# Encoder step on 8 cores: more products on ones at the start, x blocks in pairs, head 1's keys from high parts first, row copies ahead of roundings

**Profile.** One profiled execution on the slowest core, in us unless ns is written; L12 is line 12 of the kernel. 1 busy time (PEld: TensorE's weight loads), 2 busy tenths in 40 slices (PEclk: granted clock), 3 DMA queues, 4 the chain that ended last, 5 costly groups with the idle time before them and its releaser, 6 DMA issues.

```text
span 553.2 us, 11948 instructions; the slowest of 8 cores (550.5 to 553.2 us)
## 1 busy us (share of the span) xinstructions
PE 535.9 (97%) x3713; PEld 478.8 (87%) x3713; DVE 425.8 (77%) x735; ACT 353.7 (64%) x637; POOL 148.6 (27%) x270
## 2 busy tenths in 40 slices
PE   7999999999999999999999999999998989999995
PEld 6999999999999999999999999999977645565652
DVE  3867836797896749999999995178676668988994
ACT  5666733553456667776667764277566699988874
POOL 2000600422300324555555540021360001423321
PEclk8999999999999999999999999999999999999998
DMA  7956532202130898554555444565669999999801
GB/s 191 325 178 198 171 109 77 77 1 78 49 116 30 244 330 294 163 185 160 187 158 187 140 160 148 171 210 174 192 181 290 294 313 333 329 330 334 303 2 31
DMA packets 30926, 102.92 MB, mean 186 GB/s; under 512 B 3814, under 2 KB 6298, under 8 KB 30864
## 3 DMA queue, kind: packets, MB, share of 16 engines
q1 hardware_dynamic: 29744, 100.52, 56.8%
q0 software_dynamic: 656, 1.29, 1.0%
q10 hardware_dynamic: 464, 0.35, 0.3%
HBM read 100.30 MB, written 1.95 MB: 185 GB/s over the span
## 4 chain that ended last, share of the span: by engine, by line
PE 84%; ACT 4%; DVE 4%; issue 3%; DMA 2%; SPq 2%; ACTq 0%; DVEq 0%
PE ps L516 35%; PE ps L1291 12%; PE ps L687 9%; PE ps L1933 6%; PE ps L1962 5%; PE ps L1229 3%; PE ps L1929 2%; DVE w_lo L498 2%; PE ps L1466 2%; ACT w_hi L489 2%; DMA w_raw<-in_w_tiles 2%; PE ps L728 1%; PE ps L758 1%; SPq L535 1%; PE ps L705 1%
## 5 line engine op out<-in xcount | busy, mean ns | idle before, releaser
L498 DVE TENSOR_TENSOR w_lo<-w_raw,w_hi 128x1024 fp32r<-128x1024 f32 (+1 forms) x173 | 204.9, 1214 | 13.1 <-ACT w_hi L489 12.9
L489 ACT ACTIVATE w_hi<-w_raw 128x1024 fp32r<-128x1024 f32 (+1 forms) x173 | 173.3, 1036 | 9.2 <-PE ps L516 4.7
L516 PE MATMUL ps<-x_act_hi,w_hi 128*128 128x274 f32 x488 | 142.8, 293 | 1.0 <-DVE x_act_lo L1360 1.0
L516 PE MATMUL ps<-x_act_lo,w_hi 128*128 128x274 f32 x488 | 141.7, 290 | 0.0
L516 PE MATMUL ps<-x_act_hi,w_lo 128*128 128x274 f32 x488 | 141.5, 290 | 0.0
L516 PEld LDWEIGHTS ps<-x_act_hi,w_hi 128*128 128x128 f32 x488 | 92.0, 188 | 1.3 <-issue 1.1
L516 PEld LDWEIGHTS ps<-x_act_lo,w_hi 128*128 128x128 f32 x488 | 92.5, 190 | 0.1
L516 PEld LDWEIGHTS ps<-x_act_hi,w_lo 128*128 128x128 f32 x488 | 92.1, 189 | 0.0
L1291 PE MATMUL ps<-gated_hi,w_hi 128*128 128x274 f32 x176 | 51.0, 290 | 0.0
L1291 PE MATMUL ps<-gated_lo,w_hi 128*128 128x274 f32 x176 | 51.0, 290 | 0.0
L1291 PE MATMUL ps<-gated_hi,w_lo 128*128 128x274 f32 x176 | 51.0, 290 | 0.0
(11 more groups left out here) (332 smaller groups left out, 1184.7 us busy)
## 6 DMA issues: line engine op xcount, KB each, us to landing
w_raw<-in_w_tiles SPq DMA_DIRECT2D x176, 512.0 KB, 6.6
w_raw<-in_w_tiles SPq DMA_DIRECT2D x8, 384.0 KB, 3.2
x_act<-in_x_act SPq DMA_DIRECT2D x8, 137.0 KB, 4.4
x_hist<-in_x_hist SPq DMA_DIRECT2D x6, 127.0 KB, 6.8
consts<-in_consts SPq DMA_DIRECT2D x1, 731.0 KB, 11.7
sample_state<-in_state_gla SPq DMA_DIRECT2D x1, 512.0 KB, 6.3
out_gla_p<-prompt_state_new SPq DMA_DIRECT2D x1, 512.0 KB, 3.2
out_gla_s<-sample_state_new SPq DMA_DIRECT2D x1, 512.0 KB, 3.8
```

What stands on the lines that cost most here:

```text
L489: act.activation(WH[HSLOT[m]][:, 0:width(m)], WRAW[SLOT[m]][:, 0:width(m)], ACT.Copy).then_inc(w_hi, 1)
L498: v.tensor_tensor(WL[SLOT[m]][:, 0:w], WRAW[SLOT[m]][:, 0:w], f32(WH[HSLOT[m]][:, 0:w]), ALU.subtract)\
L516: mm = pe.matmul(out, w[SLOT[n] if w is WL else HSLOT[n]][:, c], x[:, k, cols], start=k == 0 and a == 0, stop=k == KT - 1 and a == 2)
```

**Timings so far.**

- median of 3 runs: 555.08 us
- the profiled execution: its own time: 554.84 us
- its span, slowest core (all 8): 553.2 us (550.5 to 553.2)
- TensorE busy: 535.9 us, 97% of the span
- VectorE, ScalarE busy: 425.8 us, 353.7 us
- TensorE's waits that the trace names, longest first: 1.8, 1.4, 1.4, 1.0, 0.6 us

**Reference program.**

```python
def gla_mixer(h, s0, w_in, w_g2, b_g2, g_onorm, w_out):
    p = h @ w_in
    q, k, v, r, gl = jnp.split(p, [...], axis=-1)
    log_a = jax.nn.log_sigmoid((gl @ w_g2 + b_g2)) / GLA_TAU
    ...

def conv_ffn(h, buf, w_up, conv_w, conv_b, w_down):
    u = h @ w_up                                   # 1024 -> 2 * 2816
    ue = jnp.concatenate([buf, u], axis=1)
    c = sum(ue[:, j:j + T] * conv_w[j] for j in range(3)) + conv_b
    g, val = jnp.split(c, 2, axis=-1)
    return (jax.nn.silu(g) * val) @ w_down, ue[:, -2:]

for layer in range(2):
    x = x + mixer(rmsnorm(x, norm_mix[layer]))     # gla_mixer, then window attention
    x = x + conv_ffn(rmsnorm(x, norm_ffn[layer]))
```

**Patch.** It touches four places. At the start five and four products on ones stand behind blocks 0 and 1, where there were two and two. x blocks 4 and 5, and 6 and 7, come in one transfer each for x_act and for x_hist, and ScalarE's wait for them is on the first block of the pair. Head 1's keys on the history part begin with the sixteen products that need high parts only, then wait for the low parts; the product for the statistics moves from between the two parts to the middle of the second. In the last feed-forward block the row copy of chunk 0 comes ahead of three roundings, and that of chunk 1 ahead of chunk 0's SiLU and one rounding.

```diff
--- before.py
+++ after.py
@@ -531,9 +531,9 @@
             sp.dma_start(GIN[:, :, :], A["w_gl"]).then_inc(s_gl, 16)
             sp.dma_start(X[:, 1, :], A["x_act"][:, 1, :]).then_inc(s_x[1], 16)
             load_tiles(sp, 0, 1)
-            for i in range(2, KT):
-                sp.dma_start(X[:, i, :], A["x_act"][:, i, :]).then_inc(s_x[i], 16)
-                sp.dma_start(XF[:, i, :], A["x_hist"][:, i, :]).then_inc(s_x[i], 16)
+            for i, n in ((2, 1), (3, 1), (4, 2), (6, 2)):
+                sp.dma_start(X[:, i:i + n, :], A["x_act"][:, i:i + n, :]).then_inc(s_x[i], 16)
+                sp.dma_start(XF[:, i:i + n, :], A["x_hist"][:, i:i + n, :]).then_inc(s_x[i], 16)
             load_tiles(sp, 1, 2)
             sp.dma_start(G2[:, :], A["g2"]).then_inc(s_con, 16)
             sp.dma_start(CON[:, :], A["consts"]).then_inc(s_con, 16)
@@ -589,7 +589,7 @@
             AHEAD = 2
             for k in range(AHEAD):
                 first_gate(k)
-                warm_up(2)
+                warm_up(5 - k)
             for k in range(KT):
                 mm = first_keys(k)
                 if k + AHEAD < KT - 1:
@@ -611,9 +611,17 @@
                 two_parts(F_K[h], T_K + h)
 
             out = [PS[:, 2 * pair(F_K[1]) + p, 0:part_n(p)] for p in range(2)]
-            fm(pe, T_K + 1, out[0], XFH, XFL, ALL)
+            hi, lo = WH[HSLOT[T_K + 1]], WL[SLOT[T_K + 1]]
+            pe.wait_ge(w_hi, PARTS_COUNT[T_K + 1])
+            for k in range(KT):
+                for x in (XFH, XFL):
+                    pe.matmul(out[0], hi[:, 128 * k:128 * k + 128], x[:, k, :], start=k == 0 and x is XFH, stop=False)
+            wait_tile(pe, T_K + 1)
+            for k in range(KT):
+                pe.matmul(out[0], lo[:, 128 * k:128 * k + 128], XFH[:, k, :], start=False, stop=k == KT - 1)
+            fm(pe, T_K + 1, out[1], XH, XL, ALL, range(KT // 2))
             statistics()
-            fm(pe, T_K + 1, out[1], XH, XL, ALL).then_inc(front_full, 1)
+            fm(pe, T_K + 1, out[1], XH, XL, ALL, range(KT // 2, KT)).then_inc(front_full, 1)
             later_keys(2)
             pe.wait_ge(low_lo, 1)
             for h in range(H):
@@ -777,7 +785,7 @@
             act.wait_ge(s_gl, 16)
             act.activation(gate_part(GH[:, :], 0, GHIGH), gate_copies(GHIGH), ACT.Copy).then_inc(xh0, 1)
             for k in range(KT):
-                act.wait_ge(s_x[k], 32)
+                act.wait_ge(s_x[k if k < 4 else k - k % 2], 32)
                 c = VEC["mix0"] + k
                 act.activation(XFH[:, k, :], XF[:, k, :], ACT.Copy, scale=NW[:, c:c + 1])
                 act.activation(XH[:, k, :], X[:, k, :], ACT.Copy, scale=NW[:, c:c + 1]).then_inc(xh0, 1)
@@ -1995,11 +2003,12 @@
             for i in range(NCH + 2):
                 if 3 <= i <= NCH:
                     first_tap(act, i - 1)
-                round_to(act, ahead(i, (12, 10, 11)[min(i, 2)]))
+                if i:
+                    round_to(act, ahead(i, (12, 10, 11)[min(i, 2)]))
                 if 1 <= i <= 2:
                     first_tap(act, i - 1)
 
-                early = i == 1 or i >= NCH - 1
+                early = i >= NCH - 1
                 if i and early:
                     ffn1_silu(act, i)
                 if i < NCH:
@@ -2009,6 +2018,8 @@
                     if i >= 2:
                         act.wait_ge(t_full, i - 1)
                     act.activation(US[i % 2][:, :], PS[0:N1, UB[i % 2], :], ACT.Copy, scale=RT[:, 2:3]).then_inc(u_rows, 1)
+                if i == 0:
+                    round_to(act, ahead(i, 12))
                 if 1 <= i <= NCH:
                     c = i - 1
                     if not early:
```

**Effect.** Run time stayed within half a per cent, up by 0.3%.

The changed kernel took 556.47 us (median of 22 runs) against 554.95 us (22 runs of the kernel before beside them). The ratio is 1.003, 95% interval 1.002 to 1.004: slower by 0.3%, about 1.5 us, where 554.2 us had been forecast. The ratios, and the means of the cores further on, leave disturbed runs out (two of the 22 of each kernel here), which the medians do not.

What follows compares the result with a forecast made beforehand. TensorE, busy 97% of the span, and the operands it waits for were taken as the bound. Front 0.6 + 0.3 = 0.9 us, last stage 0: 555.1 - 0.9 = 554.2 us, range 552.8 to 555.5.

Steps and rivals of the forecast that it cites:

- a gain of 0.9 us: Start: 0.6 us from head 1's keys beginning earlier plus 0.3 us from products on ones holding the clock.
- the danger: Start: TensorE may wait for x blocks 4 to 7, now in pairs, so 0.3 us of 0.8 is counted.
- the clock's 0.8 us gain: Start, 12 to 14 us: more products on ones may hold the clock; eight more products at full clock, some 0.8 us.
- The 0.6 us counted for the keys: Start: head 1's keys waited 0.60 us for low parts; from high parts they begin about 0.6 us earlier.
- the 1.44 us saved: Last stage: the transposes' 1.44 us wait for ScalarE's row copy goes away, but is expected back at once.
- brings 0, perhaps a loss of 0.1 us: Last stage: wait at chunk 2's third tile grows from 0.28 to about 1.8 us, so this part gains nothing.
- The way to the other side: Start: pairs arrive later, TensorE idles 1 us more before block 6, clock falls again, 0.4 us more; ends at 555.9 us.

Runs made afterwards that it cites:

- the start alone: The changed kernel with row copies and SiLU of the last stage put back where they stood before; 555.55 us against 555.28 us for the kernel before, ratio 1.0013.

**Why the prediction was wrong.**

The forecast was 554.2 us, 0.9 us faster; the kernel became 0.3% slower (556.47 against 554.95 us, interval of the ratio 1.002 to 1.004). There are two causes, of like size as far as the intervals tell. Blocks of x in pairs delayed everything at the start (the pairs alone: ratio 1.0014, interval 1.0006 to 1.0023), and the last stage's reordered copies let TensorE's clock fall (they alone: ratio 1.0015, interval 1.0004 to 1.0027). Against the forecast the start missed by more: a gain of 0.9 us was counted there, and the start's three changes alone lost some 0.7 us (ratio 1.0013, interval 0.9994 to 1.0031); for the last stage 0 was counted, and it lost some 0.8 us. What is good in the change, the products on ones and the keys from high parts, was outweighed.

- **The pairs: the step that failed first.** The prediction named the danger, that TensorE might wait for the pairs, and then counted it as a mere cut of the clock's 0.8 us gain to 0.3 us. It looked only at when blocks were used on TensorE. But ScalarE must round each block first, and from block 4 on that takes it 1.44 us a block without a gap wherever the block is there, so most of a delay of block 4 is passed on to blocks 5, 6 and 7 and to the weight tile behind them. With the pairs alone ScalarE began block 4 at 14.98 us in place of 12.76, and block 7 at 19.49 in place of 17.63 us (means of eight cores). TensorE, busy without a break from 12 to 20 us on every core before, was idle for 0.24 to 1.33 us of it in the changed kernel (0 to 0.73 us in the execution traced of another kernel with the start of before). Taking the pairs out of the changed start brought the mean span of the cores from 552.3 to 551.1 us. That is 1.2 us, and alone the pairs cost 0.6 us; why they cost more in the changed start was not tried.
- **A pair is ready when its last byte is.** On the slowest core before, one block of x_hist took 6.8 us to land and one of x_act 4.4 us (medians); in the changed kernel a pair took 8.4 and 6.3 us, and a single block 8.0 and 5.1 us. The DMA engines were busy in both (a share of 0.94 and more over 12 to 20 us on every core), so a pair can have saved them little, and it held its first block back. The Trainium skill's "DMA: Bandwidth & Descriptors", section on why a DMA increments its semaphore by 16, says that only the full 16 means that all data have landed. The trace agrees: with the pairs ScalarE's waits for block 4, up to 3.66 us long, ended with the landing of the pair's x_hist, and block 5 was never waited for behind it.
- **Head 1's keys and the clock: near the forecast together once the pairs are gone, their shares not separated.** With single blocks, the products on ones, the keys from high parts and the moved statistics gave 0.7 us on the mean of the cores (551.8 to 551.1 us), where 0.9 us had been forecast. The clock from 12 to 14 us averaged 1.00 over the cores, 0.54 before (0.69 in another kernel with the same start as before). The 0.6 us counted for the keys was a wait of the slowest core, and only three of the eight cores had it, so on the mean of the cores that term was too large. By the slowest core's time the gain is just not certain (ratio 0.9985, interval 0.9969 to 1.0001).
- **The copy's wait came back, as forecast.** The prediction said that the 1.44 us saved would be lost further on in the last feed-forward block, at the third weight tile of chunk 2, where a wait of 0.28 us would grow to about 1.8 us. It grew to 1.87 to 1.91 us on all cores.
- **The last stage "brings 0, perhaps a loss of 0.1 us": the step that failed second.** The sum had the moved wait in it and left out the clock. The two idle stretches had been 6.6 us apart, and the clock had stayed 1.00. When they were joined into one of 1.9 us, the clock fell behind it to 0.50 (1.2 GHz of 2.4) for some 3.5 us on five cores of eight, in the changed kernel and again with this part alone. A core with the fall took 110.7 us from the stage's first up-projection product to the end, one without 109.1 us, all before about 109.4 us. The slowest core sets the time, so with five of eight hit the time nearly always has a fall in it (an estimate: two executions were traced). With six unused products in the wait the clock held, all cores took 109.0 to 109.2 us, and the whole changed kernel was at 1.0005 of the time before (0.9991 to 1.0020).
- **What would have warned.** The clock had already fallen at the start of the kernel before: on its slowest core an idle stretch of 1.79 us ended at 10.07 us, and the granted clock was 0.66 from 10 to 12 us and 0.50 from 12 to 14 us. The prediction used that fall for the start and not for the wait of 1.8 us that it forecast itself.
- **The way to the other side** that the prediction gave, at 555.9 us, was that the pairs come late and the clock falls again at the start. The first half happened. The second was seen on two cores of eight only (0.50 and 0.66 from 14 to 16 us, the other six at 1.00). The falls that cost 1.6 us each were in the last stage, which this way did not name.

The Trainium skill's "TensorE: Matmul & The Clock Gate", section "What's actually happening", says that how many matmuls run slow varies from one run of the same kernel to another. The start agrees with it: from 12 to 14 us no core was at full clock in the kernel before, and three of eight were in the execution traced of the kernel with only the last stage changed. In the last stage it was five cores of eight after the same 1.9 us.

What stays open: how the 1.5 us divide exactly. The whole change with the clock held (1.0005) came out 0.4 us below the start alone (1.0013), as a last stage of 109.1 us in place of 109.4 would have it, but their intervals overlap widely. Also open is why, when VectorE made the low parts of the tile that is waited for earlier, the wait returned as 0.53 and 1.10 us further on and the kernel stayed slower (ratio 1.0015, interval 1.0002 to 1.0028). The trace shows that ScalarE's row copy and VectorE's low parts release TensorE there; no run shortened that work. The changed kernel's mean of the cores, 552.9 us, was taken in another session than the parts' (552.3 and 552.2 us), so their sum is compared by the ratios: 1.0013 and 1.0015 give 1.0028.

**What to carry to other kernels.**

When a wait is removed, follow the engine to the next thing it needs; if that is not made earlier the idle time only moves, and two short harmless pauses can join into one that costs the clock. Before joining transfers, look at which engine takes the blocks one after another and what it does without a gap: there the first block's arrival counts, not the last's. On eight cores an event that strikes each core by chance is paid nearly every time; read it per core, not from the page of one.

**What the runs showed of the hardware.**

- One idle stretch of TensorE of 1.9 us in the midst of dense work was followed by a granted clock of 0.50 on five of eight cores, in two kernels (10 of 16 cores). Stretches of 1.44 us and 0.28 us, 6.6 us apart, were not (0 of 32 cores in four kernels), nor were 0.53 us and 1.10 us, 2.7 us apart (0 of 8), nor one of 0.56 us behind unused products (0 of 8).
- The fall came after the wait had ended, not in it, by less than 0.1 to 1.5 us on the ten cores: on core 4 the wait ended at 461.50 us at clock 1.00, and the windows 462 to 464 and 464 to 466 us had 0.63 and 0.52.
- Unused products between sparse ones went with a higher clock. With nine of them behind blocks 0 and 1, 30 of 40 cores were at 1.00 from 12 to 14 us (five kernels), with four of them 6 of 24 (three kernels).
- One core of the profiled execution of the start alone was at 558.1 us where the other seven were at 550.8 to 552.6; its block 7 began 1.5 us later than any other's there. It lost 3.9 us more against core 5 near 200 us: TensorE waited 1.12 and 0.95 us for VectorE's low parts of x_act, the two waits 1.6 us apart, and the clock then averaged 0.53 from 200 to 202 us and 0.62 from 202 to 204 us. No other run repeated it.
